# The gate tiles of the second FFN multiplied in float32r and bf16 parts, the up tiles still in plain fp32

## The chip, the cores and the metric

The kernel runs as one program on all 8 cores of one Trainium2 chip. The metric is the device time of the slowest core in microseconds (us); the median over several executions counts. The cores exchange no data: each computes the final rows of its own tokens and loads the whole stream of weights for itself.

## The reference

One layer of a hybrid decoder is computed for a prompt of 1024 tokens and for 8 sample tokens, in fp32:

```python
x <- x + 1/2 * SwiGLU_1(rms(x))
u  = rms(x); p = u @ w_in          # attention, pooling, cross-attention and their gates
m  = sum_b sigmoid(gate_b(u)) * (branch_b @ w_o{b});   x <- x + m @ w_out
x <- x + 1/2 * SwiGLU_2(rms(x))    # swiglu(h) = (silu(h @ wg) * (h @ wu)) @ wd
y  = rms(x)
```

`D_MODEL` is 1024 and `D_FF` 2816. The change is in the last SwiGLU: `w2_gate` and `w2_up` are 1024 x 2816 each, `w2_down` is 2816 x 1024.

## The kernel before

**Tiles and slots.** The weights are one stream of 209 tiles of 128 x 1024 fp32 (512 KB), loaded in order by SyncE's queue. Tile t goes into the slot `SLOT[t]`. SyncE waits until the slot's previous tile, `BEFORE[t]`, is released, and then issues the load. The ring has 4 slots, and more slots open in memory that has fallen free; there are 12 from the second FFN on. Gate and up tiles of that FFN alternate: t = 143, 145, ..., 185 are the 22 gate tiles, 144, ..., 186 the 22 up tiles, and 187 to 208 the down tiles.

**Jobs.** After the first FFN the work is a list of 155 jobs. A job is one output of up to 512 columns in one of four PSUM banks (`LBANKS`). Each engine walks through the same list in order. TensorE computes job j (it waits until the output of job j - 4 has been taken, `job_taken`), VectorE takes the output, and ScalarE does what functions the job needs. The jobs that matter here are:

- 71 to 94, `branch`: three branches times 8 blocks of 128 features. VectorE multiplies each output by its gate and adds it up in `merged` (`merge_add`, which counts up `merge_step`). The two last additions, for `merged[6]` and `merged[7]`, come after the take of job 94.
- 95 to 102, `out`: `merged @ w_out`, 8 products per job, product k after `merge_step` has reached 9 + k of its second round. VectorE adds the output to `x_own`; ScalarE then scales it by the norm's gain into `u_own` and squares it into `sq2`.
- 103 to 146: `gate2` (odd) and `up2` (even), 8 products of 128x128 weights with 128x130 activations each (128 prompt tokens, 1 sample token, 1 filler). After job 103 TensorE also sums the squares for the norm. VectorE multiplies the gate by the norm's `rstd`, ScalarE applies Silu, VectorE multiplies by the up output.
- 147 to 154, `down2`.

**Two ways to multiply.** Products that are needed for a core's own 130 columns only (`for_own`) are taken in plain fp32 straight from the loaded tile. All others are split: ScalarE copies the tile to float32r (`tile_high`), VectorE subtracts that from the tile into bf16 (`tile_low`) and makes a bf16 copy of the high part, and TensorE multiplies three times. Both halves of a split stand in the engines' own order, at the head of a job: ScalarE calls `splits.until(FETCH_HIGH[j])` before its part of job j, VectorE `splits.until(FETCH_LOW[j])` before it takes job j. `FETCH_HIGH[j]` is the last tile whose slot was released by job j - 1 or earlier, `FETCH_LOW[j]` by job j - 2 or earlier. So each of the two engines waits there for the landing of a tile that it will need some ten jobs later.

Of the kernel before, what the change touches and what calls it, by code (L numbers as in the profile page):

```python
# [24 lines left out]
F32 = mybir.dt.float32  # L25
F32R = mybir.dt.float32r
BF16 = mybir.dt.bfloat16
ALU = mybir.AluOpType
# [6 lines left out]
KD = D // P  # L35
# [35 lines left out]
NOWN = P + 2  # L71
# [66 lines left out]
A_MERGED = 0  # L138
A_H2 = ZONE
A_K_TILE = A_KT + TILE  # L140
assert A_H2 + FT * NOWN <= A_K_TILE and A_K_TILE + TILE <= A_V
BR = 2 + NPOOL + MH

# [89 lines left out]
def place_tiles():  # L233

    slots, before, count, last = [], [], [], [None] * len(SLOT_FROM)
    uses = [0] * len(SLOT_FROM)
    for t in range(NT):
        free = [n for n in range(len(SLOT_FROM)) if SLOT_FROM[n] <= t < SLOT_UNTIL[n]]
        n = min(free, key=lambda m: (-1 if last[m] is None else last[m], m))
        slots.append(n)  # L240
        before.append(last[n])
        count.append(uses[n])
        last[n] = t
        uses[n] += 1
    return slots, before, count
# [5 lines left out]
def for_own(t):  # L251

    return T_Q <= t < T_V or t >= T_QM


def split_count(t):

    return sum(not for_own(n) for n in range(t + 1))


def fetches(least):
# [50 lines left out]
def decoder_step(nc, i, o):  # L312
    with ExitStack() as ctx:
# [100 lines left out]
        xr_flat = x_rounded[:, :, :].rearrange("p k t -> p (k t)")  # L414
        xh_flat = x_half[:, :, :].rearrange("p k t -> p (k t)")
        merged, h2 = area(A_MERGED, KD, NOWN), area(A_H2, FT, NOWN)
        sq2 = x_flat[:, KD * NOWN:2 * KD * NOWN].rearrange("p (k t) -> p k t", k=KD)
        y = x_flat[:, 2 * KD * NOWN:3 * KD * NOWN].rearrange("p (k t) -> p k t", k=KD)
        pair = tmp_flat[:, 0:8 * NOWN].rearrange("p (n t) -> p n t", n=8)
# [26 lines left out]
        def g_of(which, k):  # L446
            return gain[:, which * KD + k:which * KD + k + 1]
# [21 lines left out]
        class Splits:  # L469
# [4 lines left out]

            def until(self, t):
                while self.n <= min(t, NT - 1):
                    if not for_own(self.n):
                        self.one(self.n)
                    self.n += 1

# [52 lines left out]
        def _(pe):  # L533
# [8 lines left out]
                return tile_raw[n][:, b, :] if n in U_SLOTS else tile_raw[n][:, b * P:(b + 1) * P]  # L542

            def ready(t):
                if for_own(t):
                    pe.wait_ge(w_in[SLOT[t]], 16 * (USES[t] + 1))
                else:
                    pe.wait_ge(w_split_low, split_count(t))
# [204 lines left out]
            for j, job in enumerate(JOBS):  # L753
# [36 lines left out]
                elif job.kind in ("k", "z"):  # L790
# [9 lines left out]
                    for k in range(KD):  # L800
                        if j == FIRST["k"]:
                            pe.wait_ge(u_low, 2 * KD + k + 1)
                        last = corrections(ps[:, bank, 0:n], weight(job.tiles[0], k), u_pair16, k, slice(first, first + n),
                                           k == KD - 1)
                elif job.kind in ("q", "qm", "gate", "gate2", "up2"):
                    for k in range(KD):
                        if j == FIRST["q"]:
                            pe.wait_ge(sem("u_own_made"), k + 1)
                        if j == FIRST["gate2"]:
                            pe.wait_ge(sem("u_own_made"), KD + k + 1)  # L810
                        last = pe.matmul(own_out, own_weight(job.tiles[0], k), u_own[:, k, :], start=k == 0,  # L811
                                         stop=k == KD - 1)
# [69 lines left out]
        def _(act):  # L882
# [136 lines left out]
            for j, job in enumerate(JOBS):  # L1019
# [39 lines left out]
                if job.kind == "out":  # L1059
                    d = at[0]  # L1060
                    act.wait_ge(job_taken, j + 1)
                    act.activation(u_own[:, d, :], x_own[:, d, :], ACT.Copy, scale=g_of(3, d)).then_inc(sem("u_own_made"), 1)
                    act.activation(sq2[:, d, :], x_own[:, d, :], ACT.Square).then_inc(sem("squared2"), 1)
                    if d == KD - 1:
                        act.wait_ge(sem("stored"), 16 * STORES)
                        root(4, rstd[:, 0:NOWN], ps[:, 4, 0:NOWN])
# [9 lines left out]
        def _(dve):  # L1076
            order = Order(dve, sem("dve_order"))

            def split_one(t):
                dve.wait_ge(w_split_high, split_count(t))  # L1080
                low = dve.tensor_tensor(tile_low[SLOT[t]], tile_raw[SLOT[t]], tile_high[SLOT[t]].bitcast(F32), ALU.subtract)  # L1081
                order.then_wait(low)
                dve.tensor_copy(tile_high16[SLOT[t]], tile_high[SLOT[t]].bitcast(F32)).then_inc(w_split_low, 1)  # L1083

# [183 lines left out]
            def own_u(k):  # L1268

                dve.scalar_tensor_tensor(u_own[:, k, :], x_own[:, k, :], g_of(1, k), rstd[:, OWN], ALU.mult, ALU.mult  # L1270
                                         ).then_inc(sem("u_own_made"), 1)

            def merge_add(n):

                d = n % KD
                dve.wait_ge(job_taken, FIRST["branch"] + n + 1)
                if n // KD == 2:
                    dve.wait_ge(sem("merge_step"), d + 1)
                dve.tensor_tensor(merged[:, d, :], merged[:, d, :], pair[:, n % MERGE_RING, :], ALU.add
                                  ).then_inc(sem("merge_step"), 1)  # L1280

            for j, job in enumerate(JOBS):
# [67 lines left out]
                elif job.kind == "out":  # L1350
                    d = at[0]
                    dve.tensor_tensor(x_own[:, d, :], own_src, x_own[:, d, :], ALU.add).then_inc(job_taken, 1)
                elif job.kind == "down2":
                    d, raw = at[0], pair[:, 4 + at[0] % 2, :]
                    dve.tensor_tensor(raw, own_src, rstd[:, 0:NOWN], ALU.mult).then_inc(job_taken, 1)
# [3 lines left out]
                elif job.kind == "gate2":  # L1359
                    f = at[0]  # L1360
                    if f == 0:
                        dve.wait_ge(sem("rooted"), 5)
                        order.then_wait(dve.reciprocal(rstd[:, 0:NOWN], rstd[:, 0:NOWN]))
                    dve.tensor_tensor(pair[:, f % 2, :], own_src, rstd[:, 0:NOWN], ALU.mult).then_inc(job_taken, 1)
                elif job.kind == "up2":
                    f = at[0]
                    dve.wait_ge(sem("silu2"), f + 1)
# [334 lines left out]
```

## Time and profile before

| | |
|---|---|
| median of 3 runs | 909.38 us (908.32 to 911.53) |
| the profiled execution | 912.0 us by the clock of the runs, span 910.0 us on its slowest core (7) |
| TensorE matmul busy | 870.4 us, 96% of the span |
| VectorE, ScalarE, GpSimd busy | 440.6, 220.3, 72.2 us |
| DMA | 125.12 MB, mean 137 GB/s |

The span runs from the first to the last instruction of the slowest core. All times in the rows below count from the start of that span, on core 7. The profiled execution lies 2.6 us above the median of the three runs.

### The profile page before, as it was taken

Reading aid. Unit: us, or ns where it says so; the run is one execution under the profiler, and the core shown is the slowest. Engines: PE = TensorE matmul, PEld = TensorE weight load, DVE = VectorE, ACT = ScalarE, POOL = GpSimd, SP = SyncE. Lnnn points to the kernel's source line nnn. Section 1 sums busy time; section 2 is a strip of 40 time slices with the busy share of each in tenths; the row PEclk is TensorE's granted clock in tenths of the full one; section 3 lists DMA queues with packets and bytes.
Section 4 is the critical chain, followed back from the end, with each engine's and each line's share of the span. In section 5 each row is a group of like instructions: output and inputs, shape, how many; then the busy total and the mean of one; then the engine's idle time right before and its main releaser. Section 6 shows DMA issues by size and latency. Waiting matters only on the chain.

```text
span 910.0 us, 14220 instructions; the slowest of 8 cores (898.2 to 910.0 us)
## 1 busy us (share of the span) xinstructions
PE 870.4 (96%) x6240; PEld 714.6 (79%) x6240; DVE 440.6 (48%) x692; ACT 220.3 (24%) x319; POOL 72.2 (8%) x104
## 2 busy tenths in 40 slices
PE   4799999999999998999999959989999999999997
PEld 3577777777777776777777757878798899999996
DVE  6865454444444446555777986554433324111112
ACT  6431212121212122333344452021111130300010
POOL 1500000000000000000020030015144100000000
PEclk9899999999999999999999988989989999999999
DMA  7122222222222221222232234357967679999870
GB/s 237 47 71 70 71 71 70 70 70 70 71 70 73 77 82 48 70 71 71 70 123 77 78 123 139 108 205 159 330 150 215 230 238 305 302 304 300 290 255 24
DMA packets 52589, 125.12 MB, mean 137 GB/s; under 512 B 4331, under 2 KB 25979, under 8 KB 52239
## 3 DMA queue, kind: packets, MB, share of 16 engines
q1 hardware_dynamic: 49584, 113.03, 38.6%
q0 software_dynamic: 2944, 11.19, 4.5%
q8 instruction: 49, 0.80, 0.4%
q14 instruction: 12, 0.10, 0.0%
HBM read 119.29 MB, written 4.91 MB: 136 GB/s over the span
## 4 chain that ended last, share of the span: by engine, by line
PE 91%; DVE 6%; DMA 2%; issue 1%; ACT 0%; SPq 0%; DVEq 0%; ACTq 0%
PE ps L551 20%; PE ps L554 18%; PE ps L555 18%; PE ps L811 15%; PE ps L839 4%; PE ps L786 2%; PE ps L825 2%; PE ps L788 2%; PE ps L789 2%; DVE u_half L1091 2%; PE ps L830 2%; DVE w_low_half L1081 1%; DMA x_full<-in_x 1%; PE ps L646 1%; PE ps L666 1%; DVE u_half L1090 1%
## 5 line engine op out<-in xcount | busy, mean ns | idle before, releaser
L554 PE MATMUL ps<-u_half,w_low_half 128*128 128x352 bf16 (+3 forms) x1136 | 341.9, 314 | 5.2 <-DVE u_half L1091 5.2
L555 PE MATMUL ps<-u_half,w_low_half 128*128 128x352 bf16 (+3 forms) x1136 | 340.2, 313 | 0.0
L551 PE MATMUL ps<-u,w_high 128*128 128x352 f32 (+3 forms) x1136 | 226.2, 341 | 14.3 <-DVE w_low_half L1083 10.6
L551 PEld LDWEIGHTS ps<-u,w_high 128*128 128x128 f32 x1136 | 186.1, 191 | 25.9 <-issue 15.1
L554 PEld LDWEIGHTS ps<-u_half,w_low_half 128*128 128x128 bf16 x1136 | 111.3, 98 | 74.8 <-DVE u_half L1091 6.2
L555 PEld LDWEIGHTS ps<-u_half,w_low_half 128*128 128x128 bf16 x1136 | 111.9, 98 | 50.3
L1081 DVE TENSOR_TENSOR w_low_half<-w_low_full,w_high 128x1024 bf16<-128x1024 f32 x87 | 110.4, 1269 | 62.2 <-ACT w_high L885 62.0
L885 ACT ACTIVATE w_high<-w_low_full 128x1024 fp32r<-128x1024 f32 x87 | 91.4, 1053 | 124.8 <-DMA w_low_full<-in_w_stream 124.4
L920 ACT ACTIVATE act_tmp<-act_tmp 128x704 f32<-128x704 f32 x22 | 17.4, 790 | 229.8 <-DVE act_tmp L1131 229.8
L811 PE MATMUL ps<-u_own,w_low_full 128*128 128x130 f32 x576 | 69.7, 280 | 0.0
L811 PEld LDWEIGHTS ps<-u_own,w_low_full 128*128 128x128 f32 x576 | 67.3, 194 | 2.1 <-issue 2.0
L1083 DVE CAST w_low_half<-w_high 128x1024 bf16<-128x1024 f32 x87 | 63.2, 727 | 3.0
L1131 DVE TENSOR_TENSOR act_tmp<-ps,rstd 128x704 f32<-128x704 f32 x22 | 19.6, 891 | 71.0 <-PE ps L555 70.9
L932 ACT ACTIVATE u<-hid_full 128x704 fp32r<-128x704 f32 x44 | 32.4, 783 | 66.1 <-PE ps L555 66.1
L1120 DVE TENSOR_TENSOR u_half<-hid_full,u 128x704 bf16<-128x704 f32 x44 | 40.4, 918 | 0.0
L1137 DVE TENSOR_TENSOR hid_full<-ps,rstd 128x704 f32<-128x704 f32 x22 | 19.5, 885 | 40.6 <-PE ps L555 40.6
L811 PE MATMUL ps<-u_own,hid_full 128*128 128x130 f32 x320 | 37.5, 275 | 0.0
L1119 DVE CAST u_half<-u 128x704 bf16<-128x704 f32 x44 | 23.0, 523 | 28.6 <-ACT u L932 28.6
L811 PEld LDWEIGHTS ps<-u_own,hid_full 128*128 128x128 f32 x320 | 36.6, 190 | 0.0
L1333 DVE COPY gates<-ps 128x130 f32<-128x130 f32 x24 | 7.0, 292 | 46.2 <-PE ps L811 46.2
L1429 POOL DMA_DIRECT2D hid_full<-in_mem x1 | 0.6, 557 | 330.3 <-DVE u_half L1120 330.3
L811 PE MATMUL ps<-u_own,u_full 128*128 128x130 f32 x208 | 25.6, 275 | 0.0
(250 smaller groups left out, 834.6 us busy)
## 6 DMA issues: line engine op xcount, KB each, us to landing
w_low_full<-in_w_stream SPq DMA_DIRECT2D x139, 512.0 KB, 3.6
hid_full<-in_w_stream SPq DMA_DIRECT2D x35, 512.0 KB, 5.6
u_full<-in_w_stream SPq DMA_DIRECT2D x19, 512.0 KB, 6.1
x_full<-in_w_stream SPq DMA_DIRECT2D x16, 512.0 KB, 5.0
x_full<-in_x SPq DMA_DIRECT2D x8, 352.0 KB, 11.3
out_k<-hid_full POOLq DMA_DIRECT2D x1, 1284.0 KB, 10.9
hid_full<-in_mem POOLq DMA_DIRECT2D x1, 1024.0 KB, 6.6
x_full<-bias_rows POOLq DMA_DIRECT2D x4, 256.0 KB, 6.8
```

The source lines that it names most:

```text
L551: pe.matmul(out, w[0], act[:, k, 0, cols], start=first, stop=False)
L554: pe.matmul(out, w[1], act16[:, k, 1, cols], start=False, stop=False)
L555: return pe.matmul(out, w[2], act16[:, k, 0, cols], start=False, stop=last)
L811: last = pe.matmul(own_out, own_weight(job.tiles[0], k), u_own[:, k, :], start=k == 0, stop=k == KD - 1)
L839: last = pe.matmul(own_out, own_weight(t, (FT * at[0] + f) % KD), h2[:, f, :], start=f == 0, stop=f == FT - 1)
L885: act.activation(tile_high[SLOT[t]], tile_raw[SLOT[t]], ACT.Copy).then_inc(w_split_high, 1)
L932: act.activation(u[:, 4 + e % 4, 0, :], hid_f[:, f, :], ACT.Copy).then_inc(hs_high, 1)
L1081: low = dve.tensor_tensor(tile_low[SLOT[t]], tile_raw[SLOT[t]], tile_high[SLOT[t]].bitcast(F32), ALU.subtract)
L1083: dve.tensor_copy(tile_high16[SLOT[t]], tile_high[SLOT[t]].bitcast(F32)).then_inc(w_split_low, 1)
L1119: dve.tensor_copy(u_pair16[:, 4 + e % 4, 1, :], u[:, 4 + e % 4, 0, :].bitcast(F32))
L1120: dve.tensor_tensor(u_pair16[:, 4 + e % 4, 0, :], hid_f[:, e % FT, :], u[:, 4 + e % 4, 0, :].bitcast(F32), ALU.subtract).then_inc(hs_low, 1)
L1131: dve.tensor_tensor(act_tmp[:, f % 2, :].rearrange("p (c t) -> p c t", c=2), ps[:, b:b + 2, 0:HALF], by_half, ALU.mult).then_inc(sem("gate ...
```

## The change

Gate tiles of the second FFN are split, up tiles are not. A gate tile needs only the float32r copy and the bf16 remainder, since the activations come in three forms, made during the `out` jobs: `u2_parts`, a high and a low part in float32r side by side (2 x 130 columns), and `u2_top`, a bf16 copy. A gate job is then 8 products of `tile_high` with 260 columns and 8 of `tile_low` with 130 columns, the latter added to the first 130 columns of the output. VectorE adds the two halves of the output with a `tensor_reduce` into `pair` and multiplies by `rstd`. Gate tiles no longer use the slot `K_SLOT`, which moves a few tiles by one place among the slots.

```diff
+        if T_GU2 <= t < T_DOWN2 and (t - T_GU2) % 2 == 0:
+            free.remove(K_SLOT)
...
+def in_parts(t):
+
+    return T_GU2 <= t < T_DOWN2 and (t - T_GU2) % 2 == 0
+
+
+def is_split(t):
+
+    return not for_own(t) or in_parts(t)
...
-                    if not for_own(self.n):
+                    if is_split(self.n):
                         self.one(self.n)
...
+                elif job.kind == "gate2":
+                    for k in range(KD):
+                        if at[0] == 0:
+                            pe.wait_ge(sem("u2_low"), k + 1)
+                            pe.wait_ge(sem("u2_topped"), k + 1)
+                        pe.matmul(ps[:, bank, 0:2 * NOWN], weight(job.tiles[0], k)[0],
+                                  u2_parts[:, k, :, :].rearrange("p s t -> p (s t)"), start=k == 0, stop=False)
+                    for k in range(KD):
+                        last = pe.matmul(own_out, weight(job.tiles[0], k)[1], u2_top[:, k, :], start=False,
+                                         stop=k == KD - 1)
...
                     act.wait_ge(job_taken, j + 1)
+                    act.activation(u2_parts[:, d, 0, :], x_own[:, d, :], ACT.Copy, scale=g_of(3, d)).then_inc(sem("u2_high"), 1)
                     act.activation(u_own[:, d, :], x_own[:, d, :], ACT.Copy, scale=g_of(3, d)).then_inc(sem("u_own_made"), 1)
+                    act.activation(u2_top[:, d, :], x_own[:, d, :], ACT.Copy, scale=g_of(3, d)).then_inc(sem("u2_topped"), 1)
                     act.activation(sq2[:, d, :], x_own[:, d, :], ACT.Square).then_inc(sem("squared2"), 1)
...
                 low = dve.tensor_tensor(tile_low[SLOT[t]], tile_raw[SLOT[t]], tile_high[SLOT[t]].bitcast(F32), ALU.subtract)
+                if in_parts(t):
+                    low.then_inc(w_split_low, 1)
+                    return
...
+            def u2_low(d):
+
+                dve.wait_ge(sem("u2_high"), d + 1)
+                dve.scalar_tensor_tensor(u2_parts[:, d, 1, :], x_own[:, d, :], g_of(3, d), u2_parts[:, d, 0, :].bitcast(F32),
+                                         ALU.mult, ALU.subtract).then_inc(sem("u2_low"), 1)
...
-                    dve.tensor_tensor(pair[:, f % 2, :], own_src, rstd[:, 0:NOWN], ALU.mult).then_inc(job_taken, 1)
+                    order.then_wait(dve.tensor_reduce(pair[:, 6 + f % 2, :], src[:, 0:2 * NOWN].rearrange("p (s t) -> p t s", s=2),
+                                                      AX_X, ALU.add))
+                    dve.tensor_tensor(pair[:, f % 2, :], pair[:, 6 + f % 2, :], rstd[:, 0:NOWN], ALU.mult
+                                      ).then_inc(job_taken, 1)
```

Where the splits land in the engines' orders is decided by `FETCH_HIGH` and `FETCH_LOW`. On VectorE, at the passage from `branch` to `out`, the order before is this (L1345 takes a branch output, L1279 is a `merge_add`, L1352 takes an `out` job, L1363 is the first instruction of job 103):

```order
L1345 TENSOR_TENSOR act_tmp<-ps,gates 128x130 [waits job_done]
L1279 TENSOR_TENSOR hid_full<-hid_full,act_tmp 128x130 [waits merge_step,job_taken]
L1345 TENSOR_TENSOR act_tmp<-ps,gates 128x130 [waits job_done]
L1279 TENSOR_TENSOR hid_full<-hid_full,act_tmp 128x130 [waits merge_step,job_taken] x2
L1352 TENSOR_TENSOR x_own<-ps,x_own 128x130 [waits job_done] x8
L1363 RECIPROCAL rstd<-rstd 128x130 [waits rooted,job_done]
```

Now it is this (the same instructions are L1383, L1317 and L1390; L1110 is the subtraction of a split, L1308 is `u2_low`):

```order
L1383 TENSOR_TENSOR act_tmp<-ps,gates 128x130 [waits job_done]
L1317 TENSOR_TENSOR hid_full<-hid_full,act_tmp 128x130 [waits merge_step,job_taken]
L1110 TENSOR_TENSOR u_half<-u_full,u 128x8x128 [waits w_split_high]
L1383 TENSOR_TENSOR act_tmp<-ps,gates 128x130 [waits job_done]
L1317 TENSOR_TENSOR hid_full<-hid_full,act_tmp 128x130 [waits merge_step,job_taken] x2
L1390 TENSOR_TENSOR x_own<-ps,x_own 128x130 [waits job_done] x2
L1308 SCALAR_TENSOR_TENSOR hid<-x_own,gain,hid 128x130 [waits u2_high]
L1110 TENSOR_TENSOR w_low_half<-w_low_full,w_high 128x1024 [waits w_split_high]
L1390 TENSOR_TENSOR x_own<-ps,x_own 128x130 [waits job_done]
```

The subtraction for tile 143 now stands between the additions of job 93 and the take of job 94, and that for tile 145 ahead of the take of `out` job 97. Those for 147 and 149 follow at jobs 99 and 101.

On ScalarE the `out` jobs, two instructions each before, are now these for the first two (L912 is the float32r copy of a split, here of tile 143 and of tile 145; `w_in10` and `w_in0` tell of the tiles' landing):

```order
L912 ACTIVATE u<-u_full 128x8x128 [waits w_in10]
L1089 ACTIVATE hid<-x_own,gain 128x130 [waits job_taken]
L1090 ACTIVATE u_own<-x_own,gain 128x130
L1091 ACTIVATE hid_half<-x_own,gain 128x130
L1092 ACTIVATE x_full<-x_own 128x130
L912 ACTIVATE w_high<-w_low_full 128x1024 [waits w_in0]
L1089 ACTIVATE hid<-x_own,gain 128x130 [waits job_taken]
```

Four instructions for each `out` job, and the float32r copies of tiles 143, 145, 147 and 149 ahead of those of jobs 95, 96, 98 and 100, all on the one queue.

In the gate and up jobs a pair was two instructions on VectorE and one on ScalarE. Now it is four on VectorE (L1406 is the reduce, L1408 the product with `rstd`, L1413 the take of the up job):

```order
L1110 TENSOR_TENSOR w_low_half<-w_low_full,w_high 128x1024 [waits w_split_high]
L1406 TENSOR_REDUCE act_tmp<-ps 128x130 [waits job_done]
L1408 TENSOR_TENSOR act_tmp<-act_tmp,rstd 128x130 [waits dve_order]
L1413 TENSOR_TENSOR hid_full<-ps,act_tmp 128x130 [waits silu2,job_done]
L1110 TENSOR_TENSOR hid_half<-hid_full,hid 128x1024 [waits w_split_high]
```

and on ScalarE copy and Silu (L1098) in turn:

```order
L912 ACTIVATE w_high<-w_low_full 128x1024 [waits w_in2]
L1098 ACTIVATE act_tmp<-act_tmp 128x130 [waits job_taken]
L912 ACTIVATE hid<-hid_full 128x1024 [waits w_in5]
L1098 ACTIVATE act_tmp<-act_tmp 128x130 [waits job_taken]
```

The split of the tile that takes the place of gate tile j's stands at job j + 1 on ScalarE and ahead of the take of job j + 2 on VectorE. The last one, for tile 185, is at VectorE's job 135; jobs 136 to 146 have none.

## Rows read from the trace of the kernel before

**Rows 1.** The page: the chain that ended last, by engine.

```profile
PE 91%; DVE 6%; DMA 2%; issue 1%; ACT 0%; SPq 0%; DVEq 0%; ACTq 0%
```

**Rows 2.** That chain in order of time: start us, us, what.

```profile
767.14 14.33 PE ps L830 x128
...
785.04 76.97 PE ps L811 x688
862.02 39.38 PE ps L839 x352
```

**Rows 3.** Windows: stretch, its us, busy us by engine, PEclk, DMA share, GB/s.

```profile
781.50:862.00 80.50, 80.50 (x722) 80.50 (x721) 13.89 (x45) 9.12 (x26) 0.00 (x0) 1.00 0.94 305
```

**Rows 4.** Waits of SyncE's DMA queue, 700 to 910 us: total us, times, longest.

```profile
SPq L520 <- PE ps L811: 85.2, 58, 3.7
```

**Rows 5.** Timeline, 764 to 800 us: start, us, engine, line, what.

```profile
765.38 0.55 SPq L520 DMA_DIRECT2D u_full<-in_w_stream  x1
...
767.18 0.29 DVE L1345 TENSOR_TENSOR act_tmp<-ps,gates 128x130 f32<-128x130 f32 x1 [0.40 <-PE ps L825]
767.39 0.49 DVE L1279 TENSOR_TENSOR hid_full<-hid_full,act_tmp 128x130 f32<-128x130 f32 x2
...
769.29 0.40 ACT L1062 ACTIVATE u_own<-x_own,gain 128x130 f32<-128x130 f32 x1 [18.63 <-DVE x_own L1352]
769.61 0.29 ACT L1063 ACTIVATE x_full<-x_own 128x130 f32<-128x130 f32 x1
...
778.87 1.28 ACT L895 ACT_TABLE_LOAD   x1
```

**Rows 6.** DMA issues of the page, at 765.4 us, and from 790 to 862 us.

```profile
w_low_full<-in_w_stream SPq DMA_DIRECT2D x139, 512.0 KB, 3.6
...
u_full<-in_w_stream SPq DMA_DIRECT2D x1, 512.0 KB, 5.6
...
w_low_full<-in_w_stream SPq DMA_DIRECT2D x14, 512.0 KB, 5.5
```

**Rows 7.** Lines L885, L1081, L1279, L1069: duration ns min/median/max, first and last start.

```profile
L885 ACT ACTIVATE w_high<-w_low_full x87: 1039/1058/1065, 7.2 to 634.0; 128x1024 fp32r<-128x1024 f32 x87
...
L1081 DVE TENSOR_TENSOR w_low_half<-w_low_full,w_high x87: 1204/1224/2695, 8.3 to 635.3; 128x1024 bf16<-128x1024 f32 x87
...
L1279 DVE TENSOR_TENSOR hid_full<-hid_full,act_tmp x16: 283/284/288, 757.5 to 767.6; 128x130 f32<-128x130 f32 x16
...
L1069 ACT ACTIVATE act_tmp<-act_tmp x22: 311/312/313, 786.9 to 860.6; 128x130 f32<-128x130 f32 x22
```

**Rows 8.** Timeline of TensorE: a split job of 258 columns.

```profile
580.53 1.20 PE L551 MATMUL ps<-u,w_high 128*128 128x258 f32 x8
581.57 0.28 PE L554 MATMUL ps<-u_half,w_low_half 128*128 128x258 bf16 x1
581.69 0.27 PE L555 MATMUL ps<-u_half,w_low_half 128*128 128x258 bf16 x1
```

**Rows 9.** VectorE's groups by shape: two reduces (busy us, mean ns).

```profile
L1192 DVE TENSOR_REDUCE small<-hid_full 128x1 f32<-128x1280 f32 x4 | 5.9, 1486 | 0.1
...
L1166 DVE TENSOR_REDUCE gates<-u_full 128x256 f32<-128x2048 f32 x1 | 3.7, 3749 | 0.0
```

**Rows 10.** A wait at 600 us: the chain, TensorE's timeline, and its window.

```profile
592.57 5.17 DMA w_low_full<-in_w_stream
597.76 1.07 ACT w_high L885
598.85 1.24 DVE w_low_half L1081
...
603.01 2.04 PE L786 MATMUL ps<-w_high,u 128*128 128x256 f32 x8 [3.31 <-DVE w_low_half L1083]
...
601.70:608.60 6.90, 5.59 (x26) 4.61 (x27) 5.66 (x11) 2.34 (x3) 0.00 (x0) 0.51 0.20 69
```

More of the change, by code:

```diff
@@ L140 @@
 A_K_TILE = A_KT + TILE
+A_U2 = A_V + 2 * TILE
+assert A_U2 + 2 * KD * NOWN + KD * NOWN // 2 <= HID
 assert A_H2 + FT * NOWN <= A_K_TILE and A_K_TILE + TILE <= A_V
@@ L253, in for_own @@
     return T_Q <= t < T_V or t >= T_QM
+def in_parts(t):
+    return T_GU2 <= t < T_DOWN2 and (t - T_GU2) % 2 == 0
+def is_split(t):
+    return not for_own(t) or in_parts(t)
 def split_count(t):
-    return sum(not for_own(n) for n in range(t + 1))
+    return sum(is_split(n) for n in range(t + 1))
 def fetches(least):
@@ L416, in decoder_step @@
         merged, h2 = area(A_MERGED, KD, NOWN), area(A_H2, FT, NOWN)
+        u2_parts = area(A_U2, KD, 2, NOWN, dt=F32R)
+        u2_top = hid_half[:, 2 * (A_U2 + 2 * KD * NOWN):2 * (A_U2 + 2 * KD * NOWN) + KD * NOWN].rearrange(
+            "p (k t) -> p k t", k=KD)
         sq2 = x_flat[:, KD * NOWN:2 * KD * NOWN].rearrange("p (k t) -> p k t", k=KD)
@@ L544, in ready @@
             def ready(t):
-                if for_own(t):
+                if not is_split(t):
                     pe.wait_ge(w_in[SLOT[t]], 16 * (USES[t] + 1))
@@ L804, in _ @@
                                            k == KD - 1)
-                elif job.kind in ("q", "qm", "gate", "gate2", "up2"):
+                elif job.kind == "gate2":
[8 more added lines that the diff above has]
+                                         stop=k == KD - 1)
+                elif job.kind in ("q", "qm", "gate", "up2"):
                     for k in range(KD):
@@ L808, in _ @@
                             pe.wait_ge(sem("u_own_made"), k + 1)
-                        if j == FIRST["gate2"]:
+                        if j == FIRST["gate2"] + 1:
                             pe.wait_ge(sem("u_own_made"), KD + k + 1)
@@ L1352, in _ @@
                     dve.tensor_tensor(x_own[:, d, :], own_src, x_own[:, d, :], ALU.add).then_inc(job_taken, 1)
+                    if d:
+                        u2_low(d - 1)
+                    if d == KD - 1:
+                        u2_low(d)
                 elif job.kind == "down2":
```

## The prediction, made before the changed kernel ran

> **What bounds the kernel now.** I read the chain that ended last first. TensorE holds 91% of it [rows 1], and from the `out` jobs on the chain is one unbroken run of TensorE: 8 `out` jobs in 14.33 us, the gate and up jobs from 785.04 to 862.02, the down jobs for 39.38 us [rows 2]. 128 passes in 14.33 us are 0.112 us each; an fp32 product shows as two passes, so a job of 8 products takes 1.79 us and a gate-up pair 3.58 us. The window of the gate and up jobs then shows who is not the bound: TensorE is busy for all of the 80.5 us at full clock, VectorE for 13.9, ScalarE for 9.1 [rows 3]. The DMA engines look full at 0.94, but SyncE's queue spent 85.2 us there waiting for TensorE to release a slot [rows 4]: loads follow the pace of the products, about 5.5 us from issue to landing [rows 6], with a dozen slots to cover it. So before the change nobody waits for a landing in this stretch. The reader should keep that in mind, since the change makes ScalarE and VectorE wait for landings in their own order.
>
> **What is removed: time of TensorE in gate jobs.** A gate job was 1.79 us. Now it is 8 float32r products of 260 columns and 8 bf16 products of 130. A job with 258 columns spends 1.04 us on its 8 float32r products (580.53 to 581.57) and 0.12 us on a bf16 product of that width (581.57 to 581.69) [rows 8]. No row has a bf16 product of 130 columns with full weights. Half of that bounds it from below (0.06), the whole from above (0.12); I take 0.07, nearer to the half because the columns are what is halved. The gate job is then 1.04 + 0.56 = 1.60 us (1.52 to 2.00), and a pair 3.39 us (3.31 to 3.79). If TensorE set the pace, 22 pairs would give 22 x 0.19 = 4.2 us (up to 5.9).
>
> The Trainium skill ("TensorE: Matmul & The Clock Gate", section "Back-to-back issue gap") gives about 81 ns for a product of 128 columns in a stream that loads weights each time. By it the gate job would be about 1.69 us, an estimate, and the sum below at most 0.6 us more; no row here shows it.
>
> **First cost: a stall before the `out` jobs.** The subtraction for tile 143 now stands on VectorE ahead of the take of job 94, and with it ahead of the additions to `merged[6]` and `merged[7]`. Tile 143 is issued at 765.38 [rows 5] and lands 5.6 us later [rows 6], at 770.98. ScalarE's copy takes 1.06, the subtraction 1.22 [rows 7]: 773.3. Then come the take (0.29) and the first addition (0.28), so `merged[6]` is there at about 773.9. Job 95 starts at 767.14 [rows 2] and would want it 6 products or 1.34 us later, at 768.5. TensorE waits 5.4 us, where today the additions end at 767.9 [rows 5] and it does not wait at all. Everything that the `out` jobs release is issued later by as much, so nothing of this is hidden.
>
> **Second cost: ScalarE falls behind in the `out` jobs.** Let D be the end of job 95, D + 12.5 that of job 102. ScalarE had two instructions per `out` job and has four: three copies 0.32 us apart and a square of 0.29 (0.40 each alone, the next starts 0.08 before the end [rows 5]), 1.25 us per job. Between them stand the copies of tiles 145, 147 and 149 (1.06 each, each after its landing) and the table load that was there (1.28 and a small instruction, 1.4). Tile 145 is released by job 95. For landings here I take 4.9 us, between 3.6, the median of all ring loads of the run, most of them alone, and 5.5 [rows 6], because TensorE's stall has just let the queue run down. ScalarE's order is then: job 95 done by D + 1.6; tile 145 landed D + 4.9, copied 5.95; jobs 96 and 97 done 8.45; tile 147 (issued 3.6, landed 8.5) copied 9.55; jobs 98 and 99 done 12.05; tile 149 (issued 7.2, landed 12.1) copied 13.15; job 100 done 14.4; table 15.8; job 101 done 17.05; third copy of job 102 done 18.1. Job 103 wants that copy for its last float32r product, at D + 13.4 if nothing waits. TensorE stalls 4.7 us (3.3 with landings of 3.6, 5.5 with 5.5 us). VectorE's subtractions ahead of the takes of 97, 99 and 101 end before TensorE needs those banks again, so they add nothing.
>
> **Third cost: TensorE's clock.** The trace has the same chain once already: load 5.17, copy 1.07, subtraction 1.24 us, then TensorE starts again at 603.01 after 3.31 us idle, and the granted clock of the next stretch is 0.51, the 1.2 GHz level, until 608.6 [rows 10]. That is 5.6 us of work at half speed, 2.8 us lost. I expect both stalls to be followed by such a stretch and take 1.7 us for each, since part of the loss falls where TensorE would wait anyway: 3.4 us, between nothing and 5.6.
>
> **Fourth: the pace of the gate and up jobs.** Between tile 151 and tile 185 each pair is tied to a loop of ScalarE and VectorE: copy of a tile (1.06), subtraction (1.22), reduce, product with `rstd` (0.28), Silu (0.31) [rows 7], and only then the copy of the next tile, since Silu stands ahead of it on ScalarE. Without the reduce and with hand-overs of a few hundredths that is 2.91 us.
>
> The reduce of 260 to 130 elements from PSUM, with the two addends 130 apart, has no row. A reduce of 1280 adjacent elements takes 1.49 us, 1.04 ns per element and 0.15 fixed. But the one whose addends lie apart, 2048 to 256, takes 3.75 us [rows 9], 1.76 ns per element. Read per element that makes 260 x 1.76 + 150 = 0.61 us. Read per output (5.7 ns beyond the elements) it is 130 x 7.8 + 150 = 1.16 us. By the adjacent one it is 0.42. I take 0.62, the row with addends apart read in the plainer way, and keep 0.42 to 1.16.
>
> The Trainium skill ("VectorE: DVE Perf Modes", section "The perf-mode tier table") lists `tensor_reduce` at one element per cycle wherever its operands lie, which makes 0.42 us, an estimate; the row with addends apart disagrees by a factor of 1.7. By the page the sum below would be about 2.6 us less, since TensorE's pace would then decide.
>
> The loop is then 3.53 us a pair. A second loop goes through a slot: gate job ends, load lands (5.5), copy, subtraction, reduce, product (3.18 together), the gate job three pairs later (1.60): 10.4 us for three pairs, 3.45 each. TensorE's own 3.39 is below both. Landings scatter, so I take 3.55 for the 16 pairs that carry a split: 16 x 0.03 = 0.5 us won. The last 5 pairs run at 3.39 (0.95 won) and job 103 itself gives 0.2. Together 1.6 us of the possible 4.2. Down jobs and the end are as before.
>
> **The sum.** 5.4 + 4.7 + 3.4 - 1.6 = +11.9 us on the profiled execution's 912.0, 923.9. That execution lies 2.6 us above the median of 909.4; on the median the forecast is 921 us. 0.3% (2.7 us) is about what can be told from no change.
>
> **Rivals.**
> - *The reduce is paid per output.* For it: the only row with addends apart also has the most outputs. Against: nothing. The loop becomes 4.07 us, 16 pairs lose 7.8 instead of winning 0.5: 929.5 us.
> - *Landings set the pace.* Gate jobs ask for loads sooner on all cores at once. If landings go from 5.5 to 6.5 us, the loop through the slots is 3.8 us a pair, 16 x 0.25 = 4 us, and the `out` jobs lose 1 more: 926. Against: SyncE's queue waits for releases today.
> - *A cheap reduce.* If the distance of the addends costs nothing, the reduce is 0.42 us by the row with adjacent ones, the loop 3.33, and TensorE's 3.39 sets the pace: 16 x 0.16 = 2.6 us more are won, 918. For it: 1.04 ns per element is what the adjacent row shows. Against: the row with addends apart. By the rule of the Trainium skill named above it would go this way.
> - *Not slower: loads land fast.* The stalls exist because a landing is waited for. If the waiting empties the queue so far that tiles 143 to 149 land in 3.6 us, as the run's median ring load does, the stalls are 3.4 and 3.3 us, each too short to bring a long half-clock stretch, and a gate job of 1.52 us at TensorE's pace wins 5.9 back: no change, about 910. It decides at landings under about 4.2 us, and needs the low end of the gate job. Against: tile 143 is issued before any stall, and landed in 5.6 us.
>
> **Chances.** Forecast (919.5 to 923.5 or so) 0.36, reduce per output 0.22, landings 0.15, cheap reduce 0.17, not slower 0.08, unnamed 0.02. The range of 912 to 931 leaves out the last case of no change and the far end of the first two rivals together. Faster 0.03, within 0.3% 0.08, slower 0.89.
>
> **What would show it.** TensorE idle some 5 us inside the first `out` job, released by VectorE's addition; idle again about 4 to 5 us at the first gate job, released by ScalarE's copy; a granted clock of a half after each; gate jobs near 1.6 us; pairs near 3.55 us with short waits of TensorE for VectorE's takes until about job 135, and 3.39 after. The prediction fails if TensorE does not wait at job 95, if the reduce is not between 0.5 and 0.8 us, or if loads in the gate jobs take over 6 us.

## The result: 938.24 us, and the profile of the changed kernel

The changed kernel takes 938.24 us (median of 6, 935.03 to 940.52), the kernel before, run beside it, 910.29 us. The ratio is 1.0303, 95% interval 1.0273 to 1.0333. The forecast was 921 us in a range of 912 to 931: the sign is right, the size is not, and the time lies outside the range. In some executions of the kernel before, too, some cores have a lower mean clock, and the ratios leave such executions out; in the changed kernel every execution had a pair of cores or more under 0.96, so there it belongs to the result.

The cores of the profiled execution (938.53 us) say most of it. Columns: span, and mean granted clock of TensorE.

```profile
core 0: 917.4 us, clock 0.978
core 1: 913.2 us, clock 0.985
core 2: 936.5 us, clock 0.948
core 3: 933.8 us, clock 0.951
core 4: 935.3 us, clock 0.948
core 5: 932.5 us, clock 0.947
core 6: 917.7 us, clock 0.976
core 7: 910.7 us, clock 0.983
```

Four cores end at 911 to 918 us, two neighbouring pairs at 932 to 937. The windows show what parts them. First core 2, the slowest:

```profile
720.00:767.00 47.00, 46.08 (x393) 44.00 (x391) 17.90 (x68) 8.11 (x20) 0.00 (x0) 1.00 0.84 265
772.00:776.00 4.00, 4.00 (x20) 4.00 (x20) 0.29 (x1) 1.19 (x4) 0.00 (x0) 0.50 0.40 131
777.00:790.00 13.00, 11.02 (x100) 10.81 (x98) 6.25 (x14) 8.81 (x24) 0.00 (x0) 1.00 0.74 206
791.00:797.00 6.00, 4.65 (x23) 4.31 (x24) 0.71 (x2) 1.97 (x8) 0.00 (x0) 0.50 0.96 305
798.00:801.50 3.50, 3.50 (x36) 3.46 (x35) 3.15 (x5) 3.47 (x5) 0.00 (x0) 1.00 0.40 107
800.00:830.00 30.00, 29.46 (x249) 28.87 (x249) 17.53 (x32) 10.92 (x17) 0.00 (x0) 0.82 0.86 256
860.00:890.00 30.00, 30.00 (x244) 29.77 (x244) 8.35 (x24) 4.93 (x11) 0.00 (x0) 0.81 0.90 272
```

Then core 7, in the last two of these stretches:

```profile
800.00:830.00 30.00, 28.25 (x272) 27.25 (x271) 17.56 (x33) 11.32 (x17) 0.00 (x0) 1.00 0.93 289
860.00:890.00 30.00, 30.00 (x274) 29.96 (x273) 3.96 (x13) 3.36 (x8) 0.00 (x0) 1.00 0.79 252
```

The column after the engines is the granted clock. In the kernel before it was 1.00 in this part of the program [rows 3]. On core 2 it is 0.81 from about 802 us to the end, with TensorE busy nearly all the time. 0.81 is neither of the two levels of the clock (0.5 is 1.2 GHz, 1.00 is 2.4 GHz), and no core of the profile before stays at it.

The order matters. Core 2 goes to half clock twice, after a wait of TensorE in the first `out` job and after one at the first gate job, and each time it comes back to 1.00. Only some 4 us after the second return does it fall to 0.81. Its neighbour, core 3, falls within 0.3 us of it, and cores 4 and 5 fall earlier, some 3 to 4 us after the return from the first wait. Core 4:

```profile
778.00:786.00 8.00, 8.00 (x62) 8.00 (x62) 2.80 (x7) 3.68 (x10) 0.00 (x0) 0.81 0.68 224
```

Cores 0, 1, 6 and 7 have both waits and both half-clock stretches, and stay at 1.00 afterwards.

**What core 7 shows: the forecast of the stalls.** Its TensorE waits for these (engine, line waited for: us in total, times, longest):

```profile
PE ps L857 <- DVE hid_full L1317: 5.9, 1, 5.9
PE ps L827 <- DVE act_tmp L1408: 2.2, 3, 0.9
PE ps L827 <- ACT hid_half L1091: 2.0, 2, 1.5
PE ps L827 <- DVE hid L1308: 1.6, 1, 1.6
```

L857 is the first `out` job, waiting for `merge_add` (L1317); L827 are the gate jobs, waiting for ScalarE's bf16 copy (L1091), for VectorE's low part (L1308) and, later, for takes (L1408). The chain of core 2 shows how the first of these arises (start us, us, what):

```profile
762.97 5.89 DMA u_full<-in_w_stream
...
768.89 1.06 ACT u L912
...
771.12 0.29 DVE act_tmp L1383
771.40 0.21 DVE hid_full L1317
...
771.66 10.39 PE ps L857 x68
```

It is the order that was forecast: landing of tile 143, copy, subtraction, take of job 94, additions, and only then TensorE. Where the chain before had one piece of 14.33 us for the `out` jobs [rows 2], a transfer of 5.89 us now stands in it.

On core 7 the `out` jobs begin at 755.2 us and the span ends at 910.7, that is 155.5 us; in the kernel before it is 767.14 [rows 2] to 910.0, 142.9 us. So +12.6 us on a core that never falls to 0.81, where the forecast's sum was +11.9. On core 2 the same part takes 936.5 - 764.6 = 171.9 us, 29.0 more than before. It started 2.5 us earlier than in the profile before, which leaves the 26.5 us between the two executions (938.5 and 912.0). The 16.4 us between core 2 and core 7 are the part that the forecast does not have. Gate, low part, up job and down jobs, first on core 7, then on core 2:

```profile
825.28 0.95 PE ps L827 x8
826.24 0.48 PE ps L830 x8
826.72 1.84 PE ps L838 x16
...
862.74 39.39 PE ps L866 x352
```

```profile
819.13 1.07 PE ps L827 x8
820.20 0.55 PE ps L830 x8
820.75 2.21 PE ps L838 x16
...
880.43 46.93 PE ps L866 x352
```

Down jobs: 46.93 / 39.39 = 1.19, though the change leaves them alone (39.38 before [rows 2]). A pair takes 3.83 us in place of 3.27: at 0.81 the lighter gate job no longer makes up for the clock (3.58 before).

### The profile page after: what moved, and what is told of

It reads as the page before. It is cut to its first block, busy times and chain, and to the rows that moved or that the text cites. A ratio compares the mean times of both kernels' runs of the same rounds, so it can differ in the third digit from the quotient of the medians.

```text
span 936.5 us, 14318 instructions; the slowest of 8 cores (910.7 to 936.5 us)
## 1 busy us (share of the span) xinstructions
PE 886.7 (95%) x6240; PEld 729.0 (78%) x6240; DVE 471.6 (50%) x744; ACT 246.7 (26%) x357; POOL 74.2 (8%) x104
## 4 chain that ended last, share of the span: by engine, by line
PE 87%; DMA 4%; DVE 4%; POOL 2%; ACT 1%; issue 1%; SPq 1%; DVEq 0%; POOLq 0%; ACTq 0%
PE ps L568 19%; PE ps L571 18%; PE ps L572 17%; PE ps L838 11%; PE ps L866 5%; PE ps L827 2%; PE ps L803 2%; PE ps L852 2%; PE ps L805 2%; PE ps L806 2%; POOL ssum L1464 2%; DMA x_full<-in_x 1%; DMA w_low_full<-in_w_stream 1%; PE ps L830 1%; PE ps L857 1%; DVE w_low_half L1110 1%
## 5 line engine op out<-in xcount | busy, mean ns | idle before, releaser
L1110 DVE TENSOR_TENSOR w_low_half<-w_low_full,w_high 128x1024 bf16<-128x1024 f32 x95 | 119.0, 1253 | 75.8 <-ACT w_high L912 75.6
L912 ACT ACTIVATE w_high<-w_low_full 128x1024 fp32r<-128x1024 f32 x95 | 99.9, 1053 | 127.8 <-DMA w_low_full<-in_w_stream 127.3
L838 PE MATMUL ps<-u_own,w_low_full 128*128 128x130 f32 x448 | 58.9, 291 | 0.0
L838 PEld LDWEIGHTS ps<-u_own,w_low_full 128*128 128x128 f32 x448 | 55.7, 203 | 2.1 <-issue 2.0
L838 PE MATMUL ps<-u_own,hid_full 128*128 128x130 f32 x208 | 29.8, 304 | 0.0
L838 PEld LDWEIGHTS ps<-u_own,hid_full 128*128 128x128 f32 x208 | 27.9, 216 | 0.0
L1397 DVE TENSOR_TENSOR act_tmp<-ps,rstd 128x130 f32<-128x130 f32 x8 | 2.4, 294 | 42.3 <-PE ps L866 42.3
## 6 DMA issues: line engine op xcount, KB each, us to landing
out_k<-hid_full POOLq DMA_DIRECT2D x1, 1284.0 KB, 11.9
```

The lines of the kernel that those rows point to most:

```text
L912: act.activation(tile_high[SLOT[t]], tile_raw[SLOT[t]], ACT.Copy).then_inc(w_split_high, 1)
```

## The experiments

Theory A: the idle of TensorE (in the first `out` job, and at the first gate job) and its restart bring 0.81, whatever is multiplied afterwards. Theory B: the float32r and bf16 products bring it by themselves. An execution without a trace is judged by the mean clocks of its cores: under 0.97 on two cores or more is called a drop below. Of 51 executions of the kernel before beside these runs, 14 had one. That is the measure for the counts. A mean does not tell where in the program the clock fell: 0.81 over the last 155 of 910 us lowers it by 0.03 only, so a mean of 0.80 to 0.92 is too low for a fall in this part alone.

**The splits moved close to their use.** The changed kernel, with each gate tile's copy four jobs and its subtraction three jobs ahead of its use.

```diff
+FETCH_HIGH, FETCH_LOW = late(FETCH_HIGH, 4), late(FETCH_LOW, 3)
```

> The changed kernel, with each gate tile's float32r copy moved to 4 jobs and its subtraction to 3 jobs ahead of its use, so that neither engine waits for a landing there. Theory A (the stalls of TensorE and its restart bring the granted clock of 0.81): TensorE idles under 1.5 us at job 95 and at job 103, no core shows 0.81, pairs run at TensorE's own 1.45 + 1.79 = 3.24 us, 22 x 0.34 = 7 us less than before: about 903 us. Theory B (the float32r and bf16 products bring it): the stalls are gone, but from job 103 on cores fall to 0.81; gate, up and down jobs of 111 us at that clock last 137: about 929 us.

Measured: 920.09 us, 906.08 to 923.60 over five executions; a drop in four of them, none in the profiled one of 906.08. The wait of 5.6 us is gone, and of the second 1.5 us of idle are left. The wait of TensorE on core 2, and its windows around that place (half clock for 3.40 us, on cores 2 and 5 of the eight):

```profile
PE ps L836 <- ACT hid_half L1100: 1.5, 2, 0.8
```

```profile
776.60:780.00 3.40, 3.40 (x19) 3.40 (x17) 0.00 (x0) 0.00 (x0) 0.00 (x0) 0.50 0.97 371
```

So in this one execution, without the stalls and without 0.81, the same products come out at 906.08 us against 911.81 for the kernel before, and the half clock on two cores was not followed by 0.81. None of the four drops has a trace, and whether they come from the 1.5 us or from the products stayed open here.

**The waits without the products.** The changed kernel with all splits and copies, but gate products in plain fp32 from the float32r copy of the tile; the tile's remainder is left out of the computation, and there is no reduce.

```diff
-                        pe.matmul(ps[:, bank, 0:2 * NOWN], weight(job.tiles[0], k)[0],
-                                  u2_parts[:, k, :, :].rearrange("p s t -> p (s t)"), start=k == 0, stop=False)
-                    for k in range(KD):
-                        last = pe.matmul(own_out, weight(job.tiles[0], k)[1], u2_top[:, k, :], start=False,
+                        last = pe.matmul(own_out, weight(job.tiles[0], k)[0].bitcast(F32), u_own[:, k, :], start=k == 0,
```

> The changed kernel with its splits and waits in place, but each gate job is again 8 fp32 products, of the rounded copy of the tile with the fp32 activations (the tile's remainder is left out), and no reduce. Theory A: both stalls remain, cores fall to 0.81 after them as in the changed kernel; unaffected cores about 13 us longer than before, affected ones about 30: 935 to 942 us. Theory B: no core at 0.81; only the stalls and their half-clock stretches remain, 920 to 924 us.

Measured: 947.14 us, ratio 1.0385 (1.0349 to 1.0420). All four executions have a drop, and in the profiled one all eight cores fall to 0.81. Core 2, in the gate and up jobs:

```profile
800.00:830.00 30.00, 30.00 (x227) 30.00 (x227) 10.95 (x21) 9.03 (x14) 0.00 (x0) 0.81 0.83 244
```

Theory B isn't needed: plain fp32 falls just as far.

**One bare wait.** The kernel before, nothing split, with six reciprocals of 128 columns on VectorE between the end of job 94 and its take.

```diff
+if j == FIRST["out"] - 1:
+    dve.wait_ge(job_done, j)
+    for _ in range(6):
+        order.then_wait(dve.reciprocal(ssum[:, 0:P], mean[:, :]))
```

> The kernel before, nothing split, with six reciprocals of 128 columns (5.9 us) on VectorE between the end of branch job 94 and its take. TensorE then idles about 5 us inside out job 95, once. Theory A: some cores restart into a granted clock of 0.81 that lasts: gate, up and down jobs of 118 us become 145, so about 935 us where it happens, 917 where not. Theory B: no core at 0.81, about 917 us (5.1 us of waiting and 1.7 of half clock).

Measured: 938.50 us, 919.55 to 962.45 over six executions, the profiled one 939.35; a drop in five of six, one of them with means of 0.92. Core 2's wait of TensorE, and its windows:

```profile
PE ps L830 <- DVE hid_full L1279: 4.7, 1, 4.7
```

```profile
760.00:780.00 20.00, 15.32 (x115) 15.13 (x115) 9.28 (x20) 2.85 (x10) 0.00 (x0) 0.82 0.67 200
800.00:830.00 30.00, 30.00 (x228) 30.00 (x227) 4.11 (x14) 2.19 (x7) 0.00 (x0) 0.81 0.82 254
```

On core 2 the clock is a half until about 774 us, then 1.00, and 0.81 from about 779. With one wait of 4.7 us the median is some 27 us above the kernel before (911.81 beside it), and the execution without a drop 8 us. On cores 0, 1, 4 and 5 of this execution, with the same wait, the clock came back to 1.00; core 0 in the second of these windows:

```profile
800.00:830.00 30.00, 30.00 (x271) 30.00 (x270) 4.76 (x17) 2.50 (x8) 0.00 (x0) 1.00 0.95 310
```

**The same wait, filled.** As the last, and TensorE multiplies through it, into an unused bank.

```diff
+if j == FIRST["out"] and k == KD - 2:
+    for _ in range(21):
+        pe.matmul(ps[:, 6, 0:NOWN], own_weight(job.tiles[0], 0), merged[:, 0, :], start=True, stop=True)
```

> The run with the six reciprocals, and TensorE multiplying through the wait: 21 fp32 products of 130 columns into an unused bank, 4.7 us. If it is the idle of TensorE and its restart that bring 0.81: no half clock, no 0.81, 910 + 4.7 = 915 us in every run. If it is the lateness of VectorE or the shift of the cores against each other: 0.81 as with the bare stall, 937 us.

Measured: 914.51 us, ratio 1.0050 (1.0031 to 1.0068), 914.05 to 916.60, no drop in six executions. VectorE is as late as with the bare wait, and only the idle of TensorE is missing:

```profile
760.00:780.00 20.00, 20.00 (x179) 19.82 (x179) 10.32 (x25) 3.03 (x10) 0.00 (x0) 1.00 0.74 232
800.00:830.00 30.00, 30.00 (x271) 30.00 (x270) 4.99 (x17) 2.49 (x8) 0.00 (x0) 1.00 0.98 313
```

No drop in six, against five in six with the bare wait: it is TensorE's idle that counts, not that VectorE is late.

**The changed kernel, filled.** Nothing of the change is undone; 26 such products go into the wait of the first `out` job and 34 ahead of the first gate job.

```diff
+if at[0] == 0:
+    pe.wait_ge(sem("u2_low"), 1)
+    for _ in range(34):
+        pe.matmul(ps[:, 6, 0:NOWN], weight(job.tiles[0], 0)[0].bitcast(F32), x_own[:, 0, :], start=True, stop=True)
...
+if j == FIRST["out"] and k == KD - 2:
+    for _ in range(26):
+        pe.matmul(ps[:, 6, 0:NOWN], own_weight(job.tiles[0], 0), merged[:, 0, :], start=True, stop=True)
```

> The changed kernel with both its waits, and TensorE multiplying through them: 26 fp32 products of 130 columns (5.8 us) into an unused bank inside the first out job, and 34 (7.6 us) ahead of the first gate job. If the idle of TensorE is what brings 0.81: no half clock and no 0.81 on any core, 910 + 5.8 + 7.6 - 4.5 (the pairs) = 919 us. If it is the new products or the lateness of the other engines: 0.81 on two or more pairs of cores as before, 935 us or more.

Measured: 924.24 us, ratio 1.0126 (1.0095 to 1.0156), a drop in one of six (1020.64 us, means of 0.855 to 0.882, so the clock had fallen before this part); no half clock and no 0.81 from 700 to 890 us on any core of the profile. Core 2:

```profile
780.00:800.00 20.00, 20.00 (x186) 19.90 (x185) 9.67 (x18) 12.71 (x29) 0.00 (x0) 1.00 0.71 220
```

The same lateness and the same products, with 60 products more, are 14 us faster than the changed kernel. Of the 5 us over the 919 expected, most stand behind landings: on core 6, the slowest, TensorE waits 4.8 us in the gate jobs, where a transfer takes 7.22 us and another 8.28.

```profile
PE ps L831 <- DVE act_tmp L1415: 4.8, 6, 1.6
```

**Three reciprocals, and ten.** The bare wait made shorter, and in another run longer (`range(10)`).

```diff
-    for _ in range(6):
+    for _ in range(3):
```

> The kernel before with three reciprocals in place of six at the same point: TensorE idle for about 1.7 us inside the first out job, nothing split. If a restart needs no long idle (as the runs of the late splits, with 1.5 us, suggest): some pairs of cores at 0.81 from there on, 920 to 935 us in most runs. If only the long idle does it: 912 us, all clocks at 0.99 or over.

> Ten reciprocals in place of six at the out jobs: TensorE idle for about 8.6 us there. If the length decides (the 8.4 us at the gate job brought no 0.81): no 0.81, 910 + 8.6 + 5 = 924 us. If the place decides: pairs of cores at 0.81 from about 785 us to the end, 945 us.

Measured: with three, 1.7 us of idle, 911.77 us, ratio 1.0014 (0.9998 to 1.0030), a drop in 3 of 13, as often as in the kernel before. In its profile the clock does not even go to a half after it. With ten, 8.6 us of idle, 986.49 us, 942.96 to 1055.28 over four executions, a drop in all four, in the profile on cores 2, 3, 6 and 7. Core 2 of the short one, then of the long one:

```profile
755.00:765.00 10.00, 8.28 (x74) 8.09 (x74) 5.60 (x15) 1.21 (x4) 0.00 (x0) 1.00 0.84 280
765.00:775.00 10.00, 10.00 (x92) 10.00 (x91) 1.76 (x6) 4.61 (x13) 0.00 (x0) 1.00 0.78 255
```

```profile
760.00:780.00 20.00, 11.38 (x84) 11.18 (x83) 12.50 (x22) 1.81 (x6) 0.00 (x0) 0.74 0.50 161
780.00:800.00 20.00, 20.00 (x152) 20.00 (x151) 3.31 (x9) 6.78 (x16) 0.00 (x0) 0.81 0.78 216
```

**The wait at another place.** The kernel before, where TensorE waits for VectorE's last reciprocal ahead of the ninth `gate` job of the branches (about 700 us), with five reciprocals and with one, and ahead of job 111 of the second FFN (about 790 us) with five.

```diff
+if j == FIRST["gate"] + 8:
+    pe.wait_ge(sem("held"), 1)
...
+if j == FIRST["gate"] + 8:
+    dve.wait_ge(job_done, j)
+    for n in range(5):
+        last = dve.reciprocal(ssum[:, 0:P], mean[:, :])
...
+    last.then_inc(sem("held"), 1)
```

> The kernel before with a wait of TensorE of about 5 us at the ninth gate job, some 60 us ahead of the out jobs, in plain fp32 products of 130 columns. If any restart into a dense row of such products falls into 0.81 and holds: pairs of cores at 0.81 from about 700 us to the end, 200 us at 0.81 on them, up to 40 us, 945 to 955 us. If only the place in the out jobs does it: 910 + 5 + 4 for the half clock = 919 us, clocks 0.98 or over.

> The wait of TensorE at the ninth gate job (about 700 us) cut from 8.4 to about 4.5 us, the length at which the wait in the out jobs brought 0.81. If the length decides: pairs of cores at 0.81 from 710 us, 945 us or more. If the place decides: 910 + 4.5 + 3.4 = 918 us, every clock at 0.975 or over.

> The kernel before with a wait of TensorE of about 5 us at the ninth job of the second FFN, some 15 us behind the out jobs, in plain fp32. If a restart anywhere in this last, unbroken row of products brings 0.81: pairs of cores at 0.81 from about 800 us to the end, 935 to 945 us. If it is something of the out jobs alone (the merges beside them, the tiles that land): no 0.81, 910 + 5 + 3.4 = 919 us.

Measured, at the ninth `gate` job: 8.4 us of idle, 921.06 us, ratio 1.0098 (1.0071 to 1.0125), a drop in two of seven (means of 0.80 to 0.86, so the clock had fallen before this wait); 4.4 us of idle, 917.08 us, ratio 1.0067 (1.0043 to 1.0092), a drop in two of five. In both profiles every core comes back to 1.00 and stays there. At job 111: 5.3 us of idle, 932.27 us, a drop in three of four. First core 2 with 4.4 us at the `gate` job, then core 0 with 5.3 us at job 111:

```profile
700.00:720.00 20.00, 15.55 (x104) 13.92 (x103) 6.33 (x15) 2.27 (x6) 2.29 (x9) 0.83 0.40 124
720.00:760.00 40.00, 40.00 (x338) 37.83 (x337) 11.24 (x40) 8.78 (x23) 0.00 (x0) 1.00 0.78 247
```

```profile
780.00:800.00 20.00, 14.71 (x129) 14.55 (x128) 7.99 (x14) 2.90 (x6) 0.00 (x0) 0.98 0.97 310
800.00:830.00 30.00, 30.00 (x225) 30.00 (x225) 3.82 (x13) 2.19 (x7) 0.00 (x0) 0.81 0.67 212
```

So the place decides as well. With a bare wait of 4.7 to 8.6 us in the `out` and gate-up jobs 12 of 14 executions have a drop, and in each of the three profiles four of the eight cores go to 0.81. 60 us earlier 4 of 12 have one, about as often as the kernel before (14 of 51), and the wait costs about what was expected (919 and 918 us). What the later place has that the earlier one lacks isn't settled, nor why only some of the cores fall.

**No wait at all.** The changed kernel with late splits, the first gate pair in plain fp32, ScalarE's table load ahead of the `out` jobs, and its parts of u2 behind the fp32 copy and the square.

```diff
-    return T_GU2 <= t < T_DOWN2 and (t - T_GU2) % 2 == 0
+    return T_GU2 < t < T_DOWN2 and (t - T_GU2) % 2 == 0
...
-if j in (FIRST["gate2"] - 2, FIRST["down2"] + 1):
+if j in (FIRST["out"] - 2, FIRST["down2"] + 1):
     table_for(ACT.Sqrt)
...
+                    if d < KD // 2:
+                        u2_high(d)
+                    if d == KD - 1:
+                        splits.until(T_GU2 + 2)
+                        for n in range(KD // 2, KD):
+                            u2_high(n)
+                        for n in range(KD):
+                            act.activation(u2_top[:, n, :], x_own[:, n, :], ACT.Copy, scale=g_of(3, n)
+                                           ).then_inc(sem("u2_topped"), 1)
```

> The changed kernel without either wait: the copies and subtractions of gate tiles a few jobs ahead of their use, the first gate pair left in plain fp32, ScalarE's table load ahead of the out jobs, and ScalarE's fp32 copy and square ahead of the other parts of u2. If only a restart of TensorE brings the 0.81 clock (theory A): no idle of TensorE from 740 us on, no 0.81 on any core, 31 pairs at 3.28 us and two jobs saved against 3.58 us before, so 910 - 31 x 0.3 = 901 us, and the spread between runs as small as in the kernel before. If the new mixture of products brings it by itself (theory B): no idle, and still pairs of cores at 0.81, 915 to 930 us.

Measured: 903.32 us, ratio 0.9918 (0.9897 to 0.9939), a drop in one of six. It is 0.8% faster than the kernel before. Core 2:

```profile
760.00:780.00 20.00, 20.00 (x187) 19.91 (x186) 9.30 (x22) 13.59 (x36) 0.00 (x0) 1.00 0.91 294
800.00:830.00 30.00, 30.00 (x295) 29.58 (x294) 19.40 (x39) 11.40 (x19) 0.00 (x0) 1.00 1.00 311
```

TensorE waits on no core from 750 us to the down jobs, and has 295 rows in 30 us where plain fp32 at full clock has 271 (the run with the filled wait, above); a pair has 32 in either. The expectation counted 31 pairs; the FFN has 22, of which 21 are split here, so it should have said 21 x 0.31 = 6.5 us less, about 905. The ratio makes it 7.5 us.

**The short idle, filled.** The late splits again, with eight products (1.8 us) ahead of job 103.

```diff
+pe.wait_ge(sem("u2_low"), 1)
+for _ in range(8):
+    pe.matmul(ps[:, 6, 0:NOWN], weight(job.tiles[0], 0)[0].bitcast(F32), x_own[:, 0, :], start=True, stop=True)
```

> The late splits (1.5 us of idle left inside the first gate job; pairs of cores at lower clocks in four executions of five, 920 us) with eight fp32 products of 130 columns, 1.8 us, ahead of that job, so that TensorE has no idle there. If even this short idle, with the half clock that it left on two cores, is what brings 0.81: 906 us in nearly every run. If it is the mixture of float32r and bf16 products from there on: 920 us again in most runs.

Measured: 905.02 us, 902.65 to 908.13, ratio 0.9960 (0.9943 to 0.9976), no drop in nine executions. Eight products whose outputs nobody uses win 15 us on the median of the late splits (the kernel before measured 910.34 us beside this run, 911.81 beside that one), all of it by the drops: the execution of the late splits that had none took 906.08.

```profile
760.00:780.00 20.00, 20.00 (x182) 19.80 (x181) 8.67 (x26) 12.60 (x36) 0.00 (x0) 1.00 0.96 285
780.00:800.00 20.00, 20.00 (x195) 19.77 (x194) 13.04 (x24) 9.88 (x15) 0.00 (x0) 1.00 1.00 310
```

With it, the mixture of products is cleared: none of nine executions with it had a drop. The late splits' four drops in five then point to their 1.5 us of idle, though no trace shows one of them. Why 1.5 us in two pieces would do what 1.7 us in one piece did not is not shown; what the profiles differ in is that only the former left a half clock behind it, on two cores.

## Why the prediction was wrong

- **First cost, 5.4 us: right.** TensorE waited 5.9 us on core 7 and 5.6 on core 2, at the place and in the order forecast; the landing took 5.89 us where 5.6 was taken.
- **Second cost, 4.7 us: right in place and cause, a little large.** On core 7 TensorE waited 1.6 us for VectorE's low part and 2.0 for ScalarE's copy, 3.6 together, on core 2 2.0 and 2.0. ScalarE's row of copies, table load and four instructions a job ended last, as forecast.
- **From the first `out` job to the first sum of squares** the three costs were to add 13.5 us to 16.1 (14.33 and one job of 1.79). Core 2 took 794.2 - 764.6 = 29.6 us: 13.5 more. So up to there the forecast holds even on the slowest core, with errors that offset each other (9.6 us of waits where 10.1 were taken).
- **Third cost, TensorE's clock, 3.4 us: the step that failed.** The half-clock stretches were there, somewhat dearer than forecast (from the first to the last start of core 2's `out` jobs 22.5 us, against 14.2 for that many passes at full clock; without the 5.6 us of idle, 2.7 us are the clock's). But the prediction said "between nothing and 5.6": it let the cost end when the clock is back at 1.00, as after the wait in [rows 10]. On core 2 the clock does come back to 1.00, twice, and some 4 us after the second time it falls to 0.81 and stays there for the some 130 us that are left. That made the term 16.4 us larger on core 2. The upper bound came from one restart at another place of the program, and the runs at the ninth `gate` job show that the place matters: 8.4 us of idle there cost about 9 us, 4.7 us in the `out` jobs some 27 in the median. That idle and restart bring the fall is shown by filling them; why on these cores and at this place stays open.
- **The pace of the pairs, -1.6 us: a small win, as forecast, but wrong in its terms and too small.** The gate job was taken as 1.60 us and is 0.95 + 0.48 = 1.43 at full clock; the bf16 product of 130 columns is 0.06 us, the lower bound. The Trainium skill's 81 ns ("TensorE: Matmul & The Clock Gate", "Back-to-back issue gap") would have made it dearer; here it is 0.48 / 8 = 60 ns. The reduce was taken as 0.62 us and took 0.42:

```profile
L1406 DVE TENSOR_REDUCE act_tmp<-ps x22: 419/422/429, 799.3 to 878.3; 128x130 f32<-128x260 f32 x22
```

  The Trainium skill's rule for `tensor_reduce` ("VectorE: DVE Perf Modes", "The perf-mode tier table"), one element per cycle, gave 0.42, and the trace agrees; the row with addends apart [rows 9], on which the forecast leaned, was no guide for 260 elements. So TensorE's own 3.27 us sets the pace when nothing else is late. At times a landing is: on core 7 three of over 6 us stand in the chain, one of them

```profile
812.28 6.38 DMA w_low_full<-in_w_stream
```

  and TensorE waits 2.2 us for takes behind such landings, a part of what the rival on landings said. On core 7 the part from the sum of squares to the down jobs takes 862.6 - 784.5 = 78.1 us, against 78.8 before: 0.7 won. But in it the sum of squares, at half clock, takes 3.42 us in place of 1.79; from there on it is 862.7 - 788.1 = 74.6 us against 77.0 [rows 2], 2.4 won where 1.4 of the forecast's 1.6 fall.
- **The sum.** Without the fall to 0.81 it stands: core 7 has +12.6 us for the 11.9 of the forecast. That this is so close is in part luck: the second wait was 1.1 us shorter than forecast and the pairs won 1.0 more, while the half-clock stretches cost more than 3.4 (2.6 in the `out` jobs and 1.6 in the sum of squares alone). The changed kernel with its idle filled measured 924.24 us, 3 us from the forecast, but it pays for added products in place of the waits and the half clock, so it does not confirm those terms. None of the rivals held the drop to 0.81, so neither did the range.
- **The rival "not slower"** took waits of 3.3 and 3.4 us to be too short for a long half-clock stretch. [rows 10], which the prediction itself reads, has 5.6 us of work at half clock after 3.31 us of idle.

## What to carry to other kernels

A wait of the engine that sets the pace has two prices: its length, and what the clock does after the restart, which can outlast the wait by far. Read the second from a restart at the same place of the program, not from another one, and look at every core: the slowest one may run at a clock that the others do not have. If a short wait in a dense row of products can't be removed by moving work in the other engines' queues, a few products into an unused bank through it can be worth far more than they cost.

## What the runs showed of the hardware

- The clock has a third level here, 0.81 in the rows. Where a profile has it, it comes after an idle, a half-clock stretch and a few us at 1.00 (3.0 us on the changed kernel's core 4, 4.3 on its core 2, 7.6 on core 3 with the bare wait of 4.7 us), and holds until the products have ended: to 931 or 934 us on the changed kernel's cores 3 and 2, some 130 us. It takes neighbouring cores together: 2 and 3, 4 and 5 in the changed kernel; 2 and 3, 6 and 7 with the bare waits in the `out` jobs; 0 and 1, 4 and 5 with the wait at job 111; all eight in the run with the waits alone.
- The same kernel with the same wait falls on some pairs and not on others, and on other pairs the next time, so a single execution says little; only the counts (one of 21 in the three runs with the idle filled, 12 of 14 with bare waits of 4.7 to 8.6 us in this part, 14 of 51 in the kernel before) tell kernels apart.
- The Trainium skill ("TensorE: Matmul & The Clock Gate", "Part 1: The HAM clock gate") describes a limit of 13/16 of the clock for a whole die once a third core of it multiplies densely, held while the load lasts. The level, 0.81, and the holding agree. The rest differs: in the kernel before all eight cores multiply through the same part at 1.00 (core 7 in [rows 3]), and in the changed kernel two cores of a die are at 0.81 while its other two are at 1.00.
